# Query product in three split passes, and the convolution's statistics placed earlier

### What is the reference?

```python
q  = (rms_norm(q_lat, q_lat_g[l]) @ w_q_up[l]).reshape(b, s, N_HEADS, QK_DIM)     # 512 -> 8 x 192
kv = (rms_norm(kv_lat, kv_lat_g[l]) @ w_kv_up[l]).reshape(b, s, N_HEADS, NOPE_DIM + V_DIM)
...
u = u_val * jax.nn.sigmoid(u_gate)
u = causal_depthwise_conv(u, dw_w[l], dw_b[l])                 # 31 taps, 1024 channels
u = jax.nn.silu(layer_norm(u, conv_ln_g[l], conv_ln_b[l]))
u = u @ w_pw[l] + b_pw[l]
```

### What was edited?

The query product takes the latent in two parts, high and low, instead of the raw float32 latent, and so becomes a split product of three passes; its weights are split too, unit by unit. The latent is split once for each layer: ScalarE writes the high part before the cgate product's evacuations, VectorE the low part before the kv product. The last part of the convolution's mean moves from beside unit 1 of q to beside unit 6 of kv; the variance moves from beside unit 3 of q to beside unit 1, and with it the root (unit 4 to 2), the reciprocal and scaling (5 to 3), and the activation (6 to 4).

```diff
-LAST_MEAN_STEP = 1
-VAR_STEP = 3
+LAST_MEAN_STEP = 6
+VAR_STEP = 1
...
+        lat_hi = at("lat_hi", W2 + 6, [P, 4, T], F32R)
+        lat_lo = at("lat_lo", W2 + 20, [P, 4, T], F32R)
...
             G["q", l] = product("q", a["w_q_up"][l], 4, 2 * QK, [(0, 2), (2, 2)], 4, "b",
-                                lat[:, 0:4, :], None, lambda i, k, B: (i * B + k) * 2 * QK,
+                                lat_hi, lat_lo, lambda i, k, B: (i * B + k) * 2 * QK,
                                 ada=(3 + 3 * l, 16, 1))
...
                 halves(G["gate", l], lambda i, k, q: gate[:, 2 * k + q, :], ACT.Silu)
+                act.wait_ge(lat_ready, l + 1)
+                act.activation(lat_hi[:], lat[:, 0:4, :], ACT.Copy).then_inc(lat_hi_done, 1)
                 halves(G["cgate", l], lambda i, k, q: cgate[:, 2 * k + q, :], ACT.Silu)
...
+                dve.wait_ge(lat_hi_done, l + 1)
+                dve.tensor_tensor(lat_lo[:], lat[:, 0:4, :], lat_hi[:].bitcast(F32), ALU.subtract).then_inc(lat_split, 1)
                 through(G["kv", l])
...
-                multiply(G["kv", l])
+                multiply(G["kv", l], lambda _, n: mean(CT // 2 - 1) if n == LAST_MEAN_STEP else None)
 
                 def variance(_, n):
-                    if n == LAST_MEAN_STEP:
-                        mean(CT // 2 - 1)
                     if n == VAR_STEP:
                         pe.wait_ge(ln_squared, l + 1)
                         summed(f"var{l}", [ln_sq[:, c, :] for c in range(CT)])
 
+                pe.wait_ge(lat_split, l + 1)
                 multiply(G["q", l], variance)
```

More of the change, by code:

```diff
@@ L273, in program @@
         root_done = sem("root_done")
+        lat_hi_done = sem("lat_hi_done")
+        lat_split = sem("lat_split")
         rstd_ready = sem("rstd_ready")
```

### Where does the old version spend its time?

How to read it: one execution, slowest core, us unless ns; L and a number is a source line. 1 busy time by engine, 2 the same in 40 slices (tenths; PEclk the granted TensorE clock), 3 DMA queues, 4 the chain that set the end, 5 groups by cost and what they waited for, 6 DMA issues and landing times.

```text
span 2278.6 us, 39649 instructions
## 1 busy us (share of the span) xinstructions
PE 2151.8 (94%) x15541; PEld 2041.6 (90%) x15541; DVE 1702.9 (75%) x2347; ACT 966.9 (42%) x1513; POOL 215.0 (9%) x130
## 2 busy tenths in 40 slices
PE   2389999999999999999999999999999999999997
PEld 2389997889999978999999998999999999988886
DVE  6988997797899976877875886778776566654554
ACT  2144445325544353354454445455544444443443
POOL 0000481000006700033000000000000000000000
PEclk9589999999999999999999999999999999999999
DMA  9989965896898577969946995568866555565663
GB/s 329 349 279 367 303 172 194 276 322 218 301 366 257 148 273 252 315 171 297 364 131 229 377 368 191 172 201 274 275 208 203 181 183 184 182 215 185 191 193 123
DMA packets 390359, 559.46 MB, mean 246 GB/s; under 512 B 25543, under 2 KB 316943, under 8 KB 389724
## 3 DMA queue, kind: packets, MB, share of 16 engines
q1 hardware_dynamic: 386304, 550.70, 73.6%
q0 software_dynamic: 1456, 4.28, 0.8%
q10 hardware_dynamic: 2476, 2.82, 0.4%
HBM read 555.57 MB, written 2.18 MB: 245 GB/s over the span
## 4 chain that ended last, share of the span: by engine, by line
PE 84%; DVE 6%; ACT 3%; issue 3%; DMA 3%; SPq 0%; ACTq 0%; DVEq 0%
PE gemm L1714 79%; DMA ada_first<-in_ada_w 2%; DVE w_lo L1174 2%; DVE ada_even L1142 1%; PE stat L1738 1%; ACT w_hi L785 1%; DMA w_raw<-in_w_in 1%; DVE ada_acc L1161 1%; DVE ada_odd L1142 1%; DVE scr L1221 0%; PE bankT L1819 0%; PE gemm L1808 0%; PE bankO L1808 0%; PE stat L1887 0%; DVE h_lo L1226 0%
## 5 line engine op out<-in xcount | busy, mean ns | idle before, releaser
L1714 PE MATMUL gemm<-h_hi,w_hi 128*128 128x256 f32 (+1 forms) x3312 | 944.6, 285 | 18.0 <-DVE h_lo L1226 12.6
L1174 DVE TENSOR_TENSOR w_lo<-w_raw,w_hi 128x1024 fp32r<-128x1024 f32 x540 | 654.6, 1225 | 387.0 <-ACT w_hi L785 386.1
L1714 PE MATMUL gemm<-h_lo,w_hi 128*128 128x256 f32 (+1 forms) x3312 | 940.0, 284 | 0.0
L1714 PE MATMUL gemm<-h_hi,w_lo 128*128 128x256 f32 (+1 forms) x3312 | 939.8, 284 | 0.0
L785 ACT ACTIVATE w_hi<-w_raw 128x1024 fp32r<-128x1024 f32 (+1 forms) x604 | 620.1, 1041 | 695.7 <-PE gemm L1714 570.0
L1714 PEld LDWEIGHTS gemm<-h_hi,w_hi 128*128 128x128 f32 (+1 forms) x3312 | 635.4, 192 | 20.8 <-issue 15.6
L1714 PEld LDWEIGHTS gemm<-h_lo,w_hi 128*128 128x128 f32 (+1 forms) x3312 | 635.6, 192 | 0.6
L1714 PEld LDWEIGHTS gemm<-h_hi,w_lo 128*128 128x128 f32 (+1 forms) x3312 | 635.5, 192 | 0.3
L1142 DVE SCALAR_TENSOR_TENSOR ada_even<-ada_raw,c_act,ada_even 128x1024 f32<-128x1024 f32 x160 | 210.1, 1313 | 6.1 <-DMA ada_raw<-in_w_ada 2.7
L659 POOL TENSOR_TENSOR w_lo<-w_raw,w_hi 128x1024 fp32r<-128x1024 f32 x64 | 160.9, 2519 | 413.7 <-ACT w_hi L785 413.4
L1142 DVE SCALAR_TENSOR_TENSOR ada_odd<-ada_raw,c_act,ada_odd 128x1024 f32<-128x1024 f32 x128 | 168.6, 1317 | 5.8 <-DMA ada_raw<-in_ada_w 3.1
(11 more groups left out here) (350 smaller groups left out, 2670.9 us busy)
## 6 DMA issues: line engine op xcount, KB each, us to landing
w_raw<-in_w_in SPq DMA_DIRECT2D x264, 512.0 KB, 6.0
w_raw<-in_w_up SPq DMA_DIRECT2D x176, 512.0 KB, 4.6
ada_raw<-in_ada_w SPq DMA_DIRECT2D x160, 512.0 KB, 7.2
ada_raw<-in_w_ada SPq DMA_DIRECT2D x160, 512.0 KB, 6.0
w_raw<-in_w_out SPq DMA_DIRECT2D x96, 512.0 KB, 6.4
w_raw<-in_w_down SPq DMA_DIRECT2D x88, 512.0 KB, 3.8
ada_first<-in_ada_w SPq DMA_DIRECT2D x32, 512.0 KB, 8.8
ada_late<-in_w_ada SPq DMA_DIRECT2D x32, 512.0 KB, 5.2
```

The costliest lines, as they stand in the source:

```text
L1174: dve.tensor_tensor(w_lo[:, fixed % PARTS, 0:sz], w_raw[:, fixed % RAW, 0:sz], w_hi[:, fixed % PARTS, 0:sz].bitcast(F32), ALU.subtract).th ...
L1714: last = pe.matmul(half(g, k, q), left, right, start=(kt == 0 and j == 0 and (q == 0 or g.wide)), stop=(u == len(g.units) - 1 and t == nk ...
```

### What were the times without the change?

| what | before |
| --- | --- |
| median of 3 runs | 2280.25 us (2279.64 to 2283.26) |
| profiled execution | 2280.35 us, span 2278.6 us |
| TensorE matmul busy | 2151.8 us (94%) |
| VectorE busy | 1702.9 us (75%) |
| ScalarE busy | 966.9 us (42%) |
| GpSimd busy | 215.0 us (9%) |
| mean granted TensorE clock | 0.979 |
| chain that ended last, TensorE's share | 84% |

### Faster or slower?

The kernel needs nearly the same time, 0.25% more.

| what | before | after |
| --- | --- | --- |
| median of 12 runs each, side by side | 2279.43 us | 2285.64 us |
| ratio after to before, 95% interval | | 1.0025 (1.0017 to 1.0033) |
| profiled execution | 2280.35 us, span 2278.6 us | 2285.35 us, span 2283.5 us |
| TensorE matmul busy | 2151.8 us | 2145.9 us |
| VectorE busy | 1702.9 us | 1720.2 us |

One of the 12 runs after took 2420.96 us at a granted clock of 0.838, where the others had 0.97 to 0.98, and is left out of the ratio. The kernel is 6.2 us slower, although TensorE is busy for 5.9 us less. The stretch from the first matmul of the key-value product (kv) to the first of the pointwise product (pw) is 3.00 us longer in layer 0 (359.95 to 402.92, against 359.05 to 399.02) and 3.03 us in layer 1 (804.04 to 847.03, against 799.65 to 839.61). Twice three microseconds is 6.0 of the 6.2 us.

The account below looks back on a forecast made before the run. TensorE, busy 94% of the span, bounds the kernel. Stalls near 9 us a layer, less 4.0 us of matmuls and 1 to 2 us of variance and waits, lose about 3 us; twice that: 2280.25 + 6 = 2286.5 us, between 2276 and 2292.

Parts of the forecast that it names:

- TensorE's saving: Query product: 96 split passes at an estimated 0.173 us take 16.6 us against 20.6 native, saving 4.0 us a layer.
- The waits: Query units wait for ScalarE copies and VectorE subtractions: stalls of 0.5, 1, 1, 0.5, 4.4, 1.5 us, near 9 a layer.
- The sum: Per layer: stalls near 9 us, less 4.0 us of matmuls and 1 to 2 us of variance and waits: about 3 lost.
- little more than 1: Stalls of the old query stage before the change, in us, set against near 9 us a layer after it.
- The gap before the third unit: Query product: third unit's copy stands behind ScalarE's variance work; the moved variance, 3.6 us of matmuls, fills most of the gap.
- The statistics: Query stage: the variance and its waits shrink by 1 to 2 us a layer; moving the last mean changes only its place.
- Nothing behind gives the loss back: From the pointwise product on: it starts about 3 us later a layer, and nothing behind it idles enough to recover that.
- The strongest way to the other side: Earlier normalisation leaves seventh and eighth units unstalled: gain about 3 us a layer, 2274 us; faster by over 0.2%: 0.15.

### Why was the prediction right?

The forecast was 2286.5 us, slower by 6 us; measured were 2285.64 us, slower by 6.2 us (ratio 1.0025, 1.0017 to 1.0033).

**The main cause.** The query weights come in eight units, one weight load each. As a split product every unit waits for a copy on ScalarE and a subtraction on VectorE, while both are busy with the convolution's normalisation, and those waits eat more than TensorE saves: 8.2 us lost in a layer, against 4.0 us less of matmuls and 1.2 us of older waits that went, make the stage 3.0 us longer. With the split of the query weights left out, the rest of the change unchanged, the kernel took 2269.97 us, 0.42% less than before and 15.7 us less than with the change; the stage from the key-value to the pointwise product was 36.15 us a layer instead of 42.97. With the normalisation cut to 8 columns the stage was 39.72 us and the wait of 3.75 us before the seventh unit was gone.

**TensorE's saving.** It was sized at 4.0 us a layer from a spacing of 0.173 us for a pass of 384 columns. That spacing was measured (12 passes in 2.07 us). How it came out of the 0.12 us for 256 columns was not said: in proportion to the columns it would have been 0.18 us, and the saving 3.4 us. Busy time fell by 5.9 us over two layers and not by 8.0, in part because the seventh unit ran at half clock, 1.6 us longer in each.

**The waits.** They were followed through the program order of the two engines, and put at 0.5, 1, 1, 0.5, 4.4 and 1.5 us, the last two before the seventh and the eighth unit, near 9 us in all. The trace has 0.61, 0.52, 0.66, none, 3.75 and none. The fourth was missing because VectorE's subtraction and modulation piece took 2.07 us a unit and not the 2.3 us reckoned, no longer than TensorE's 2.07 us. The last did not show as a wait: after the 3.75 us TensorE ran at half clock, the seventh unit took 3.71 us instead of 2.07, and so was still busy while the eighth unit's weights were being split. At full clock, by estimate, it would have been a wait of 1.6 us, and the end would have been where the chain on ScalarE put it, at either clock. The halved clock was not in the forecast; by that estimate the miss cost nothing in this kernel.

**The sum.** With the native product and the statistics moved, the stage had no wait and took 38.76 us; less 4.0 us that is 34.8 us, and with the change it took 42.97 us, so 8.2 us were lost: 5.5 us in the four waits, 1.6 us in the slow seventh unit, and about a quarter of a microsecond more at each wait before the passes follow each other closely again. The forecast took 4.0 us and 1 to 2 us off its 9 us, and is not clear on whether the waits of the old stage, "little more than 1", are part of the 1 to 2; read one way it leaves 3 to 4 us a layer, read the other way 2 to 3. Measured, they are the same 1.2 us, and 8.2 - 4.0 - 1.2 is 3.0. So the terms were right within a microsecond each, and that the total came within 1 us is in part luck.

**The gap before the third unit.** It was said that the variance fills most of it. The variance filled 3.4 of the 5.1 us between the second and the third unit. With the variance and the mean put back to their old places, the split product waited 8.71 us there and the kernel took 2296.69 us.

**The statistics.** Moving them alone, with the native product, was worth 1.2 us a layer (38.76 us instead of 39.97; 2276.83 us), within the 1 to 2 us put down for it. The change as a whole hides this gain.

**Nothing behind gives the loss back.** The pointwise product took 27.79 us after and 27.86 before, and the next product began 79.83 us after the key-value product instead of 76.90: the loss of the stage is still there. Behind the second layer the profiled run after makes up 2.5 us, spread over the second block, which the change does not touch; runs of one kernel scatter by as much (2278.2 to 2283.26 us before).

**The strongest way to the other side** was that the normalisation, started earlier, would be out of the way in time; it was not. Moving it behind the last unit does not help either: with that order the seventh unit did not wait, the pointwise product waited 3.84 us for its activated input and then ran its first part at half clock, and the kernel took 2285.82 us. With the modulation pieces cut to 8 elements instead, the seventh unit's wait fell to 1.07 us, but the eighth waited 2.47 us for ScalarE, and the kernel took 2283.85 us. VectorE's queue and ScalarE's queue bind within a few microseconds of each other, so shortening one of them brings back only a part; leaving the normalisation out brings the kernel level with before, and leaving the split out is the only one of these cuts that makes it faster. Whether a start of the mean earlier in the key-value product would free enough room was not tried.

The Trainium skill, "ScalarE: Activation LUTs", section "What ACT_TABLE_LOAD costs", has about 1283 ns for a table load, which is one length of that chain; the trace agrees, with 1.28 us for the load before the key's root.

### What carries over to other kernels?

Where one engine is the bottleneck, a cheaper form of its work that needs preparation by others must be priced by their program order in that very stage: lay out what stands before each piece of preparation, not how busy the other engines are on average (75% and 43% here). Split a change of two parts before judging it; here moving the statistics gained 1.2 us a layer and the split on top of it lost 4.2. Parts need not add: the same move was worth 5.8 us a layer once the product was split (the stage took 48.78 us without it, 42.97 with it). And a wait that was moved behind the query product came back at the next product, with a slower clock on top.

### What did the runs show of the hardware?

After some waits TensorE's granted clock fell from 1.00 (2.4 GHz) to 0.50 (1.2 GHz) for a few microseconds of work. In the changed kernel, after an idle time of 3.75 us, it was 0.50 from 397.0 to 400.1 us, with passes of 384 columns 0.32 us apart instead of 0.17. With the normalisation moved behind the query product, after 3.84 us, the pointwise product was 2.8 us longer in one layer and 1.8 us in the other. With the modulation pieces cut down the clock stayed at 1.00 after a wait of 1.07 us and fell after the next, of 2.47 us; the last unit took 3.45 us instead of 2.07.

How long a wait did this is seen when the eight traces are taken together, the first 125 us left out. After all idle times of TensorE from 0.97 to 1.76 us the clock stayed at 1.00, also after the 1.74 us with the normalisation cut to 8 columns. After all 16 of 2.47 us and more it fell. Between them lie 32 of 1.91 to 1.96 us: it fell after 20 and stayed after 12, and not always the same at one place of the program. The kernel before waited 1.91 us at 565.41 and then had 0.50 from 566.5 to 568.4; with the statistics moved alone it waited 1.92 us at 563.14, at the same place, and kept 1.00. So one wait of 1.9 us can be enough, and whether it was differed from run to run.

Whether the time is lost depends on what follows: where the next unit had to wait for another engine anyway, nothing was lost by the estimate above; where TensorE set the pace again, the pointwise product was longer by the 2.8 and 1.8 us.

The Trainium skill, "TensorE: Matmul & The Clock Gate", section "What's actually happening", knows two states of this clock, 1.2 GHz after idleness and 2.4 GHz after activity; the granted clocks of 0.50 and 1.00 in the stretches above agree.
